# Two transformer blocks on one core: a key-side rotary turn by a matrix, and three reorderings on TensorE

### What does this kernel compute?

```python
cos, sin = rope_tables(positions)
q_rope = apply_rope(q_rope, cos[:, :, None, :], sin[:, :, None, :])
k_rope = apply_rope(k_rope_in, cos, sin)
sc = (jnp.einsum('bqhd,bkhd->bhqk', qn, k_nope)
      + jnp.einsum('bqhr,bkr->bhqk', qr, k_rope)) * scale

def apply_rope(t, cos, sin):
    t1, t2 = t[..., :16], t[..., 16:]
    return jnp.concatenate([t1 * cos - t2 * sin, t2 * cos + t1 * sin], axis=-1)

def expert_block(args):          # 32 experts, 512 hidden columns each
    xb, e = args
    hb = jax.nn.silu(xb @ w_gate[e]) * (xb @ w_up[e])
    return hb @ w_down[e]
```

### What was edited?

The key's rotary columns are projected in four groups of 32 output rows that each sum a quarter of the inputs, ScalarE copies the four partial sums out, and one product with a constant matrix ("turner", which GpSimd builds) adds them up and lays out the key with its halves swapped and signed. VectorE multiplies with cosine and sine and keeps key parts of 64 rows instead of 32, so that on the query side the rotary columns of four heads share one job and need no sum; the plain columns of two heads share another. GpSimd spreads cosine and sine over the partitions. The scores' product has 128 rows of depth instead of 96. In each run of pairs the second pair's first product moves ahead of the first pair's second. Two marks of the front run and three of the feed-forward run are left out. In the expert loop, the down product of the last but one expert, and VectorE's reading of it, move ahead of the last expert's products.

```diff
--- before.py
+++ after.py
@@ -203,11 +203,14 @@
         p.pair(*((name, t, who[name]) for name, t in pair), [inputs(name, t) for name, t in pair],
                (lambda: p.job("ssq", 0, "act")) if pair is FRONT_PAIRS[-1] else lambda: None)
     p.rotation(range(BANKS))
-    p.job("kr", 0, "dve", column_blocks("w_in", D, ("rope", None, kr)))
+    p.job("kp", 0, "act", column_blocks("w_in", D, span(kr, ROPE)))
     p.job("sskv", 0, "act")
-    for h in range(H1):
-        base = h * (NOPE + ROPE)
-        p.job("uq", h, "dve", column_blocks("w_uq", QR, ("rope", base, base + NOPE)))
+    p.job("kr", 0, "dve")
+    heads = [h * (NOPE + ROPE) for h in range(H1)]
+    for j in range(H1 // 4):
+        p.job("uq", j, "dve", column_blocks("w_uq", QR, ("ropes",) + tuple(b + NOPE for b in heads[4 * j:4 * j + 4])))
+    for j in range(H1 // 2):
+        p.job("un", j, "act", column_blocks("w_uq", QR, ("pair", heads[2 * j], heads[2 * j + 1])))
     for i in range(H1 // 2):
         p.job("uk", i, "act", column_blocks("w_ukv", KVR, ("pair", 2 * i * P, (2 * i + 1) * P)))
     p.align(8)
@@ -271,13 +274,9 @@
     if kind == "cols":
         c = w[:, cols[1]:cols[1] + cols[2]]
         out[:, :c.shape[1]] = c
-    elif kind == "rope":
-        if cols[1] is not None:
-            out[:, :NOPE] = w[:, cols[1]:cols[1] + NOPE]
-        r, h = cols[2], ROPE // 2
-        out[:, 64:96] = w[:, r:r + ROPE]
-        out[:, 96:96 + h] = w[:, r + h:r + ROPE]
-        out[:, 96 + h:] = w[:, r:r + h]
+    elif kind == "ropes":
+        for j, at in enumerate(cols[1:]):
+            out[:, ROPE * j:ROPE * (j + 1)] = w[:, at:at + ROPE]
     elif kind == "pair":
         out[:, :64] = w[:, cols[1]:cols[1] + 64]
         out[:, 64:] = w[:, cols[2]:cols[2] + 64]
@@ -763,13 +762,15 @@
     if not started:
         pair_starts(c, pe, pairs[0], fresh > 0)
     pair_opens(c, pe, pairs[0])
+    pair_starts(c, pe, pairs[1], fresh > 1)
     for j, h in enumerate(pairs):
         pair_second(c, pe, h)
         if j:
             pair_closes(c, pe, pairs[j - 1])
             closed(j - 1)
         if j + 1 < len(pairs):
-            pair_starts(c, pe, pairs[j + 1], j + 1 < fresh)
+            if j:
+                pair_starts(c, pe, pairs[j + 1], j + 1 < fresh)
             pair_opens(c, pe, pairs[j + 1])
         pair_third(c, pe, h)
     last()
@@ -899,11 +900,26 @@
     some(value)
     gemm("kvc", 1, lambda k: raw[:, k, :], DT)
     pe.wait_ge(c.sem("h1"), DT + 4)
-    pairs_pe(c, pe, front_pairs(c), last=lambda: column_sums("ssq", 3))
-    gemm("kr", 0, lambda k: h[:, k, :], DT)
+    pairs_pe(c, pe, front_pairs(c), 1, last=lambda: column_sums("ssq", 3))
+    if c.reused("kp", 0):
+        pe.wait_ge(*c.bank_free("kp", 0))
+    at = c.plan.first["kp", 0]
+    for k in range(DT):
+        if k == 0 or (at + k) % CHUNK == 0:
+            pe.wait_ge(*c.landed(at + k))
+        r = k % 4 * BLK
+        m = pe.matmul(c.bank("kp", 0)[r:r + BLK, :], c.weight(at + k)[:, 0:BLK], h[:, k, :], start=k < 4, stop=k >= 4)
+    m.then_inc(c.sem("job_done"), 1)
     column_sums("sskv", 2)
-    for i in range(H1):
+    pe.wait_ge(*c.put_away("kp", 0))
+    pe.wait_ge(c.sem("turner"), 1)
+    if c.reused("kr", 0):
+        pe.wait_ge(*c.bank_free("kr", 0))
+    pe.matmul(c.bank("kr", 0), turner(c), sq[:, 3, :], start=True, stop=True).then_inc(c.sem("job_done"), 1)
+    for i in range(H1 // 4):
         gemm("uq", i, lambda k: qn[:, k, :], 3, ready=None if i else "qn")
+    for i in range(H1 // 2):
+        gemm("un", i, lambda k: qn[:, k, :], 3)
     pe.wait_ge(c.sem("kvn"), 2)
     for i in range(H1 // 2):
         gemm("uk", i, lambda k: kvn[:, k, :], 2)
@@ -927,9 +943,10 @@
             hd, t = head_and_tile(i)
             pe.wait_ge(*c.bank_free("sc", i))
             bank = c.bank("sc", i)
-            pe.wait_ge(*c.put_away("uq", hd))
+            pe.wait_ge(*c.put_away("uq", hd // 4))
+            pe.wait_ge(*c.put_away("un", hd // 2))
             pe.wait_ge(*c.put_away("uk", hd // 2))
-            pe.matmul(bank, qT[0:96, hd, t * P:(t + 1) * P], kT[0:96, hd, :], start=True, stop=True) \
+            pe.matmul(bank, qT[:, hd, t * P:(t + 1) * P], kT[:, hd, :], start=True, stop=True) \
                 .then_inc(c.sem("job_done"), 1)
         if i < 2:
             values(2 + i)
@@ -989,7 +1006,7 @@
     some(gate)
     gemm("fu", 0, lambda k: raw2[:, k, :], DT)
     pe.wait_ge(c.sem("h2"), DT + 4)
-    pairs_pe(c, pe, up_pairs(c))
+    pairs_pe(c, pe, up_pairs(c), 0)
 
     def down_squares(j):
 
@@ -1083,14 +1100,17 @@
     for t in range(2):
         a.activation(sq[:, t, :], kvc[:, t, :], ACT.Square).then_inc(c.sem("squares"), 1)
     used[0] += 1
+    a.wait_ge(*c.finished("kp", 0))
+    a.activation(sq[:, 3, :], c.bank("kp", 0), ACT.Copy).then_inc(c.emptied("act", "kp", 0), 1)
     root("sskv", KVR, c.view(TMP_ + 2 * S, S))
     for rows in (c.xs_blocks, c.y_blocks[NE - LAST:NB]):
         a.dma_start(rows, c.args["zeros"].to_broadcast([rows.shape[0], SLOTS, D])).then_inc(c.sem("zeroed"), 16)
-    for i in range(H1):
-        a.wait_ge(*c.finished("uq", i))
-        bank = c.bank("uq", i)
-        a.activation(qT[0:NOPE, i, :], bank[0:NOPE], ACT.Copy, scale=(NOPE + ROPE) ** -0.5) \
-            .then_inc(c.sem("q_plain"), 1)
+    for i in range(H1 // 2):
+        a.wait_ge(*c.finished("un", i))
+        bank = c.bank("un", i)
+        a.activation(qT[0:NOPE, 2 * i, :], bank[0:NOPE], ACT.Copy, scale=(NOPE + ROPE) ** -0.5)
+        a.activation(qT[0:NOPE, 2 * i + 1, :], bank[NOPE:P], ACT.Copy, scale=(NOPE + ROPE) ** -0.5) \
+            .then_inc(c.emptied("act", "un", i), 1)
     for i in range(H1 // 2):
         a.wait_ge(*c.finished("uk", i))
         bank = c.bank("uk", i)
@@ -1236,7 +1256,7 @@
         v.tensor_scalar(c.view(HG_, DT, S)[:, k, :], x[:, k, :], c.vec("norm1_g", k), None, ALU.mult) \
             .then_inc(c.sem("h1"), 1)
     v.wait_ge(c.sem("positions"), 16)
-    ang, turns = tmp[64:P, 3, :], tmp[64:P, 4, :]
+    ang, turns = tmp[64:P, 5, :], tmp[64:P, 4, :]
     v.tensor_copy(turns, c.view(TMP_ + 2 * S, S)[64:P].bitcast(I32))
     v.drain()
     v.tensor_scalar(ang, turns, c.vec("freq")[64:P], None, ALU.mult)
@@ -1328,13 +1348,8 @@
             weight_sums(c, v, fronts[j + 2].n)
         some_taps(FRONT_LOWER)
 
-    def rotate(bank, out, scale):
-
-        v.scalar_tensor_tensor(out[64:96], bank[64:96], scale, tab[64:96], ALU.mult, ALU.mult)
-        m = v.scalar_tensor_tensor(tmp[64:96, 5, :], bank[96:P], scale, tab[96:P], ALU.mult, ALU.mult)
-        return m
-
-    v.wait_ge(c.sem("table"), 1)
+    cosines = c.view(COS_, S)
+    v.wait_ge(c.sem("table"), 2)
     v.wait_ge(*c.put_away("ssq", 0))
     v.reciprocal(rstd, rstd)
     v.drain()
@@ -1342,22 +1357,22 @@
     value(CT - 1)
     v.wait_ge(*c.finished("kr", 0))
     bank = c.bank("kr", 0)
-    rotate(bank, kr, 1.0).then_inc(c.emptied("dve", "kr", 0), 1)
-    v.drain()
-    v.tensor_tensor(kr[64:96], kr[64:96], tmp[64:96, 5, :], ALU.add).then_inc(c.sem("kr_turned"), 1)
+    v.tensor_tensor(kr[64:P], bank[64:P], cosines[64:P], ALU.mult)
+    v.tensor_tensor(tmp[64:P, 5, :], bank[0:64], tab[0:64], ALU.mult).then_inc(c.emptied("dve", "kr", 0), 1)
+    v.drain()
+    v.tensor_tensor(kr[64:P], kr[64:P], tmp[64:P, 5, :], ALU.add).then_inc(c.sem("kr_turned"), 1)
     v.wait_ge(*c.put_away("sskv", 0))
     v.reciprocal(rstd_kv, rstd_kv)
     v.drain()
     rows_times_root(kvc, kvc, "kv_norm_g", 2, "kvn", rstd_kv)
-    for i in range(H1):
+    for i in range(H1 // 4):
         v.wait_ge(*c.finished("uq", i))
         bank = c.bank("uq", i)
-        v.wait_ge(c.sem("q_plain"), i + 1)
-        rotate(bank, qT[:, i, :], (NOPE + ROPE) ** -0.5)
-        v.drain()
-        v.tensor_tensor(qT[64:96, i, :], qT[64:96, i, :], tmp[64:96, 5, :], ALU.add) \
-            .then_inc(c.emptied("dve", "uq", i), 1)
-        v.drain()
+        for j in range(4):
+            r = slice(j * ROPE, (j + 1) * ROPE)
+            v.scalar_tensor_tensor(qT[64:96, 4 * i + j, :], bank[r], (NOPE + ROPE) ** -0.5, cosines[r], ALU.mult, ALU.mult)
+            m = v.scalar_tensor_tensor(qT[96:P, 4 * i + j, :], bank[r], (NOPE + ROPE) ** -0.5, tab[r], ALU.mult, ALU.mult)
+        m.then_inc(c.emptied("dve", "uq", i), 1)
     some_taps(QUERY_TAPS)
     n = H1 * TT
     for i in range(n + 1):
@@ -1555,11 +1570,43 @@
     rows_times_root(x, x, "norm_f_g", DT, "block1", rstd)
 
 
+COS_ = TMP_ + 4 * S
+
+
+def turner(c):
+
+    return c.view(TMP_ + 3 * S, P)
+
+
 def first_pool(c, g):
     kT, kr = c.view(BIG_ + 4096, H1, S), c.view(C_ + 5 * S, S)
+    turn, half = turner(c), ROPE // 2
+    g.memset(turn, 0.0)
+    g.drain()
+    for at in (ROPE, 2 * ROPE):
+        g.tensor_copy(turn[:, at:at + ROPE], c.stack[:, :])
+        g.drain()
+    for to, of in ((0, half), (half, 0)):
+        part = c.stack[:, of:of + half]
+        g.tensor_copy(turn[:, to:to + half], part)
+        g.drain()
+        at = 3 * ROPE + to
```

(25 more changed lines are left out.)

### Where does the old version spend its time?

How to read it: one execution, slowest core, us unless ns; L and a number is a source line. 1 busy time by engine, 2 the same in 40 slices (tenths; PEclk the granted TensorE clock), 3 DMA queues, 4 the chain that set the end, 5 groups by cost and what they waited for, 6 DMA issues and landing times.

```text
span 2130.4 us, 25495 instructions
## 1 busy us (share of the span) xinstructions
PE 2082.8 (98%) x9765; PEld 1427.4 (67%) x9765; DVE 1101.0 (52%) x2017; ACT 480.0 (23%) x1020; POOL 141.0 (7%) x277
## 2 busy tenths in 40 slices
PE   9999999999999999999999999999999999999997
PEld 5745874778888887446875498888845545545452
DVE  7875776688888432396456854344455111111115
ACT  3145111122222001317448233111001000000002
POOL 0000000000000000000102130000001000000001
PEclk9999999999999999999999999999999999999999
DMA  4291222435553311221221103222344999999997
GB/s 171 99 318 67 68 90 89 178 121 186 187 185 118 99 64 70 79 80 63 77 80 60 60 21 134 81 94 83 139 197 189 407 427 428 427 421 428 427 428 295
DMA packets 46123, 385.41 MB, mean 181 GB/s; under 512 B 7145, under 2 KB 7273, under 8 KB 20777
## 3 DMA queue, kind: packets, MB, share of 16 engines
q1 hardware_dynamic: 31536, 317.39, 37.9%
q0 software_dynamic: 14176, 49.06, 6.6%
q10 hardware_dynamic: 289, 17.30, 2.3%
HBM read 369.54 MB, written 35.68 MB: 190 GB/s over the span
## 4 chain that ended last, share of the span: by engine, by line
PE 90%; DMA 4%; DVE 4%; DVEq 1%; issue 1%; ACT 1%; SPq 0%; ACTq 0%
PE banks L715 35%; PE banks L3290 9%; PE banks L1870 9%; PE banks L572 6%; PE banks L841 5%; PE banks L3418 5%; PE banks L3303 5%; PE banks L2018 4%; DMA arena<-in_experts 4%; PE banks L2165 3%; PE banks L1977 1%; PE banks L1959 1%; PE banks L956 1%; PE banks L932 1%; PE banks L1920 1%
## 5 line engine op out<-in xcount | busy, mean ns | idle before, releaser
L715 PE MATMUL banks<-ring 128*128 128x256 f32 x1888 | 438.3, 380 | 5.3 <-ACT ring L804 4.6
L715 PEld LDWEIGHTS banks<-ring 128*128 128x128 f32 x1888 | 357.7, 190 | 59.2 <-ACT ring L804 7.2
L715 PE MATMUL banks<-arena,ring 128*128 128x256 f32 x1640 | 383.3, 379 | 0.4 <-DVE banks L810 0.4
L715 PEld LDWEIGHTS banks<-arena,ring 128*128 128x128 f32 x1640 | 311.0, 190 | 45.5 <-issue 2.0
L1870 PE MATMUL banks<-arena,ring 128*128 128x512 f32 x432 | 187.8, 593 | 0.7 <-DVE arena L2693 0.7
L1870 PEld LDWEIGHTS banks<-arena,ring 128*128 128x128 f32 x432 | 81.4, 190 | 100.3 <-issue 98.7
L3418 PEld LDWEIGHTS banks<-arena 128*128 128x128 f32 x1024 | 118.3, 194 | 30.2 <-issue 29.0
L2246 ACT ACTIVATE arena<-banks 128x512 f32<-128x512 f32 (+3 forms) x156 | 81.3, 536 | 235.0 <-PE banks L715 85.9
L841 PE MATMUL banks<-arena,ring 128*128 128x512 f32 x304 | 133.5, 594 | 0.0
L3418 PE MATMUL banks<-arena 128*128 128x128 f32 x1024 | 124.2, 280 | 5.7 <-issue 4.6
L3562 DVE TENSOR_TENSOR arena<-arena,banks 128x256 f32<-128x256 f32 x32 | 13.5, 420 | 216.4 <-ACT arena L3525 216.4
(11 more groups left out here) (420 smaller groups left out, 2486.9 us busy)
## 6 DMA issues: line engine op xcount, KB each, us to landing
arena<-in_experts SPq DMA_DIRECT2D x52, 2048.0 KB, 23.5
ring<-in_stream SPq DMA_DIRECT2D x94, 1024.0 KB, 4.9
ring<-in_experts SPq DMA_DIRECT2D x44, 2048.0 KB, 21.8
arena<-in_w_adaT POOLq DMA_DIRECT2D x48, 512.0 KB, 4.6
ring<-in_down SPq DMA_DIRECT2D x16, 704.0 KB, 5.5
expert_results<-arena POOLq DMA_DIRECT2D x60, 128.0 KB, 7.3
arena<-modulation_rows POOLq DMA_DIRECT2D x5, 512.0 KB, 7.0
arena<-in_xT SPq DMA_DIRECT2D x2, 1024.0 KB, 7.0
```

The lines of the kernel that those rows point to most:

```text
L715: m = pe.matmul(out, weights[:, k * P:(k + 1) * P], moving[:, k, :], start=first and k == 0, stop=k == 3, skip_group_check=True)
```

### How long did it take before?

| | before |
|---|---|
| median of 3 runs | 2131.71 us (2131.68 to 2133.35) |
| profiled execution | 2132.08 us, span 2130.4 us |
| granted clock of TensorE, mean | 0.996 |
| TensorE products busy | 2082.8 us (98% of the span) |
| VectorE / ScalarE / GpSimd busy | 1101.0 / 480.0 / 141.0 us |
| chain that ended last | TensorE 90%, DMA 4%, VectorE 4% |
| DMA rate, slices 32 to 39 of 40 (53 us each) | 421 to 428 GB/s |

### Did it help?

Change in run time: -1.0%.

The changed kernel took 2110.47 us as the median of 4 runs (2109.51 to 2111.23), the kernel before 2131.70; the ratio is 0.9897 with a 95% interval from 0.9886 to 0.9908. Runs of one kernel fall into two groups some 1.3 us apart (the kernel before took 2131.3 to 2131.7 us in nine of 19 later runs and 2132.5 to 2133.3 us in the other ten), so two medians can differ by about 1 us without a change in the program.

What follows compares the result with a forecast made beforehand. TensorE, busy for 98% of the span, was taken to set the time nearly everywhere. Savings of 9 + 4.6 + 1.1 + 2.7 = 17.4 us, rounded to 17, led from 2131.70 to 2114.5 us, between 2110.5 and 2121.

Steps and rivals of the forecast that it cites:

- Projections: Key and query projections: six query products fewer save 5.2 us, the key's narrower products 4.3 us; 9 us in sum.
- The 0.5 us allowed for VectorE holding the attention back: Start of the attention: VectorE, needing fewer turning operations, should not delay it by more than about 0.5 us.
- Early first products: Six runs of pairs: the next pair's first product fills each wait for ScalarE's seeds, 4.6 us together.
- Marks left out: Runs of pairs: five marks go, priced by the next product's start 0.22 us behind one, 1.1 us together.
- The down product moved ahead of the last expert's products: End of the expert loop: 2.7 us of 3.63 us go, less if the last weights land late.
- the forecast's way to a slower kernel: Expert loop: moved product awaits its weights, delaying last products 3.65 us, plus 1.4 us VectorE reading; 2137 us, slower 0.03.
- The rival that the experts' stream of weights would not start earlier: Expert loop: weights' stream does not start earlier with TensorE, only the last term stays, 2129 us; no separate chance given.

### Why the forecast had the direction and most terms right, and its sum wrong

The main cause of the 21.2 us: the key and query projections gave 8.8 us by fewer and narrower products, the bank of the last feed-forward pair gave 6.6 us, and the early first products of the pairs about 1 us at each of five runs. The forecast had the first and the third and lacked the second. It said 2114.5 us, and not below 2110.5; the 2110.47 us measured lie under that by less than the runs differ. That it was off by no more than 4 us is in part luck: the missing 6.6 us were offset by terms that came out smaller than forecast and by a loss of 1.8 us at the start of the experts that no term held.

- **The missing term: banks.** This is the step that failed. The forecast summed what the diff removes and moves, 17.4 us, and so took every other wait of TensorE as unchanged; the banks stand nowhere in it. But the plan of banks is a rotation: with one job fewer in the projections every later job moved, the last feed-forward pair left the banks 4 and 5 that the first down pair needs, and a wait of 3.92 us for VectorE went away together with a stretch at half clock behind it. Putting the old order of banks back into the changed kernel made it 2118.43 us instead of 2110.47, with the wait of 3.92 us back; giving the new order to the kernel before made it 2125.97 instead of 2132.48, and the wait was gone. With the turn alone, without early products, with all marks and the down product in its old place, the kernel took 2118.74 us and had no such wait either. The wait was in the list that the forecast read, as 3.9 us for VectorE, and was not asked about.
- **The clock behind the wait.** The 22 records behind the 3.92 us took 7.43 us at a granted clock of 0.50 and 4.91 us without the wait. With TensorE kept busy by 16 constant products while it waited for the same release in the kernel before, they took 4.99 us at a clock of 1.00 (that run took 2130.07 us instead of 2132.48, which by itself is not clear of noise). So the wait cost 4.1 us from start to start and about 2.5 us behind it.
- **Projections, forecast 9, measured 8.8 us.** Six query products fewer and a key product that runs four at a time: right. The products forecast at 0.86 us each fell away, the key's 16 records, now 32 columns wide, took 1.92 us in place of 7.03 (forecast 1.8), and the scaled queries came just in time. The 0.5 us allowed for VectorE holding the attention back did not occur.
- **Early first products, forecast 4.6 us over six runs of pairs.** The second pair's first product fills the wait for ScalarE's seeds. Four runs gave 1.0 to 1.1 us each and a fifth, the feed-forward one, 1.7 us together with its three missing marks. A wait cost more than the 0.75 us of idle time in the records, as a standstill also breaks the overlap of records: a record lasts 0.38 us, but the next one starts 0.22 us behind it when nothing stands between. The sixth run, in the front, gave 0.2 us with its two marks: the second pair's seeds stand behind ScalarE's sine, which needs VectorE's angles at about 48 us, and TensorE now waits 0.9 us for them. What was filled in at the start was waited for 10 us later.
- **Marks left out, five at 0.22 us, forecast 1.1 us.** The three in the feed-forward run are worth about 0.7 us (1.7 us at its start, less 1.0 for the early product); what the two in the front gave went into the wait for the sine.
- **The down product moved ahead of the last expert's products, forecast 2.7 us, measured 1.5.** TensorE's last down product did come 3.5 us sooner, and the moved product did not push the last products back, which was the forecast's way to a slower kernel: it filled 2.30 and 1.74 us in which TensorE had stood for the last weights. The term was read from TensorE alone; the end is set by VectorE's sums of gathered rows, which start when the DMA has brought those rows (3.34 us of waiting), and that hangs on the results of earlier experts that were stored, not on the last products. Of the 1.5 us, 1.27 are a wait of VectorE for the last down product that is gone.
- **The rival that the experts' stream of weights would not start earlier** fell: the loop began 19.6 us earlier and kept 19.5 of it to its end. (The rate near 428 GB/s that the rival went by, in the kernel before, held from 1704 us on; in the slice from 1651 us it was 407.)
- **A loss that no term held, 1.8 us at the start of the experts.** TensorE stands there twice for the routing on VectorE, 1.36 and 1.14 us before, 1.69 and 1.15 us after. Before, the clock stayed up and the first 64 records took 7.41 us; after, it fell, as the windows of the changed kernel show:

```profile
1604.00:1608.10 4.10, 1.35 (x10) 1.24 (x10) 2.29 (x10) 0.22 (x1) 0.00 (x0) 0.96 0.55 230
1608.10:1610.00 1.90, 1.89 (x9) 1.89 (x10) 1.53 (x6) 0.00 (x0) 0.00 (x0) 0.50 0.00 0
```

The same place in the timelines, before and after:

```profile
1629.20 7.41 PE L3418 MATMUL banks<-arena 128*128 128x128 f32 x64 [1.14 <-DVE arena L3214]
...
1608.12 8.86 PE L3465 MATMUL banks<-arena 128*128 128x128 f32 x64 [1.15 <-DVE arena L3261]
```

The 64 records took 8.86 us, 1.45 more, and the first wait 0.33 more. The longer first wait, 1.68 to 1.69 us, stands in all three programs with the turn and in none of the others. The dip stands in the traces of all programs that carry the turn or the new order of banks, and not in those of the kernel before and of the one that was only kept busy at the down products. That does not show that the dip belongs to the program. One execution of each was traced, and the kernel before with the new order of banks stood for the same 1.36 and 1.15 us as the kernel before, and yet its 64 records took 9.04 us, at first at a clock of 0.55. Its runs took 2125.4 to 2126.4 us in seven cases and 2127.4 to 2128.4 us in three, of which the traced one is the longest, so it may dip in some executions and not in others. Whether the changed kernel always loses these 1.45 us stays open.

### What carries over to other kernels?

When buffers or banks are handed out by rotation, count the claims ahead of every later stage before and after an edit: one job more or fewer can decide whether a stage far away begins with a wait, and fixing such an order by hand is a one-line gain of its own (about 6 us here). Price a wait of TensorE by its length and the granted clock behind it, and ask of every wait in the list which buffer it is for, also of those that the edit does not touch. A product moved ahead pays only as far as the next engine in the chain is free, so follow the move to the last instruction and not to the end of the engine's own work.

### What was not expected of the hardware?

A standstill of 3.92 us of TensorE was followed by some 5 us at a granted clock of 0.50, which cost 2.4 to 2.5 us. At the start of the experts, two stands of 1.4 to 1.7 and 1.15 us, with 1.35 us of products between them, were followed by a lower clock in four of the six executions traced here, while it stayed at 1.00 in two; and of three executions with stands of the same length (1.36 to 1.37 and 1.14 to 1.15 us) two kept the clock and one did not.
